# Two encoder layers with a routed expert stage: three expert pieces split earlier, the router's products in halves, the norm factors on another engine, and 36 constant turns

### What is the reference?

```python
D_MODEL, SEQ, DEPTH = 1024, 256, 2
N_EXPERTS, TOP_K, D_FF_EXPERT = 8, 2, 3584
...
for layer in range(DEPTH):
    h = rms_norm(x, attn_norm_g[layer])
    ...                                   # latent attention and differential attention
    merged = g_a * (o_a @ w_branch_a[layer]) + g_b * (o_b @ w_branch_b[layer])
    x = x + merged @ w_out[layer]
    h = rms_norm(x, ffn_norm_g[layer])
    if layer % 2 == 0:
        x = x + swiglu(h, dense_w_gate[j], dense_w_up[j], dense_w_down[j])
    else:
        x = x + moe_swiglu(h, moe_w_router[j], moe_w_gate[j], moe_w_up[j], moe_w_down[j])

def moe_swiglu(h, w_router, w_gate_e, w_up_e, w_down_e):
    t = h.reshape(b * s, d)
    logits = (t @ w_router).astype(jnp.float32)
    top_vals, top_idx = lax.top_k(logits, TOP_K)
    top_w = jax.nn.softmax(top_vals, axis=-1)
    combine = jnp.sum(jax.nn.one_hot(top_idx, N_EXPERTS) * top_w[..., None], axis=1)
    for e in range(N_EXPERTS):
        out = out + combine[:, e:e + 1] * swiglu(t, w_gate_e[e], w_up_e[e], w_down_e[e])
```

### Which lines change?

Five edits.

1. ScalarE and VectorE split the first three expert pieces (`EARLY = 3`) inside the output projection, ahead of the router. The expert's high buffers are taken in another order, so that piece 0 gets the one that the layer leaves first. Until then all splits of expert pieces came after the router.
2. The router's products run in two halves: eight matmuls on the first 512 columns, then the transposes f2 and f3, then the other eight. Both row tiles are taken in turn.
3. After the logits TensorE turns the identity matrix 36 times into the bank proj1 (`warm`).
4. The refinement of the last norm factors moves from VectorE to GpSimd, five small operations with waits between; VectorE waits for it before `sc1`.
5. VectorE's product of `x_tok` and the gain row for the first half (L2091) moves behind the last two additions to `x_tok`.

```diff
@@ TensorE
+            def warm(l, job, n):
+                bank, k = JOBS[l, job]
+                o = take(bank, k)
+                for i in range(n):
+                    m = nc.tensor.transpose(o[:, 0:P], c_("ident"), c_("ident"))
+                    if i == n - 2:
+                        m.then_inc(full[bank], 1)
+                m.then_inc(free[bank], 1)
...
             def route(l):
-                turn_x(l, "f", 2)
-                turn_x(l, "f", 3)
                 pe.wait_ge(row_in, 32)
                 o = open_(l, "logit")
+                for k in range(DB):
+                    if k == DB // 2:
+                        turn_x(l, "f", 2)
+                        turn_x(l, "f", 3)
...
+                    for t in range(TT):
...
                 m.then_inc(full["trans1"], 1)
+                settle()
+                warm(l, "warm", 36)
 
                 pe.wait_ge(sel_ready, 1)
@@ ScalarE, end of attention
+                if l == DEPTH - 1:
+                    for k in range(EARLY):
+                        act.wait_ge(hi_used, PRE - HIGH + k + 1)
+                        act.wait_ge(gran_full[k], 16)
+                        A(w_hi[k][:], w_raw[k], ACT.Copy).then_inc(gran_hi, 1)
@@ ScalarE, route and experts
-                act.wait_ge(gran_full[0], 16)
-                A(w_hi[0][:], w_raw[0], ACT.Copy).then_inc(gran_hi, 1)
+                act.wait_ge(gran_full[EARLY], 16)
+                A(w_hi[EARLY][:], w_raw[EARLY], ACT.Copy).then_inc(gran_hi, 1)
...
-                high(1, 0)
-                high(2, 0)
                 gathered(lambda bank: bank_use(bank, 0, rnd))
-                high(3, 0)
@@ VectorE, end of attention
+                first_low(0)
+                add_row(l, "o", 0, 0)
+                first_low(1)
+                add_row(l, "o", 0, 1)
+                first_low(2)
@@ VectorE, route
+                turned_32(1)
+                add_rows(l, "o", 1)
                 dve.wait_ge(row_in, 32)
                 gained(0)
-                turned_32(1)
-                add_rows(l, "o", 1)
...
-                row_factors(l, 1)
                 o = of(l, "logit")
...
+                dve.wait_ge(rsx_ready, n + 1)
                 V.tensor_tensor(sc1[:, 3], sc1[:, 3], rsx[:, n], ALU.mult).then_inc(route_exp_in, 1)
@@ VectorE, experts (first round)
-                low(0, 0)
+                low(EARLY, 0)
                 expert_weights(DEPTH - 1)
-                gathered(lambda n: along(n, rnd, 2 * EXPERTS), (0,))
-                low(1, 0)
-                gathered(lambda n: along(n, rnd, 2 * EXPERTS), (1,))
-                low(2, 0)
+                for half in range(2):
+                    gathered(lambda n: along(n, rnd, 2 * EXPERTS), (half,))
                 one_weight(0)
-                low(3, 0)
                 count_rounds(DEPTH - 1)
                 step(0, 0)
@@ GpSimd
+            n = 2 * DEPTH - 1
+            pool.wait_ge(xs_ready, n + 1)
+            m_, y, sq_ = msx[:, n], rsx[:, n], rqx[:, n]
+            G_.tensor_scalar(m_, ssx[:, n], 1.0 / D, EPS, ALU.mult, ALU.add)
+            G_.tensor_tensor(sq_, y, y, ALU.mult)
+            pool.drain()
+            G_.tensor_tensor(sq_, sq_, m_, ALU.mult)
+            pool.drain()
+            G_.tensor_scalar(sq_, sq_, -0.5, 1.5, ALU.mult, ALU.add)
+            pool.drain()
+            G_.tensor_tensor(y, y, sq_, ALU.mult)
+            pool.drain().then_inc(rsx_ready, 1)
```

More of the change, by code:

```diff
@@ L163, in bank_table @@
             put(l, "trans1", "logit")
+            put(l, "proj1", "warm")
             put(l, "proj2", "rank")
@@ L173 @@
 WS, HS = 14, 6
+EARLY = 3
 def along(k, rnd, per_rnd, e=0, per_e=0):
@@ L1557, in experts @@
                 if not first_round(rnd):
-                    high(0, 0)
-                high(1, 0)
-                high(2, 0)
+                    for k in range(EARLY):
+                        high(k, 0)
                 gathered(lambda bank: bank_use(bank, 0, rnd))
-                high(3, 0)
+                if not first_round(rnd):
+                    high(EARLY, 0)
                 step(0, 0)
```

36 lines of the change are left out of this document (22 added, 14 removed).

### What does the profiler show before the change?

How to read it: one execution, slowest core, us unless ns; L and a number is a source line. 1 busy time by engine, 2 the same in 40 slices (tenths; PEclk the granted TensorE clock), 3 DMA queues, 4 the chain that set the end, 5 groups by cost and what they waited for, 6 DMA issues and landing times.

```text
span 1765.5 us, 23496 instructions
## 1 busy us (share of the span) xinstructions
PE 1724.9 (98%) x8150; PEld 1421.5 (81%) x8150; DVE 1396.0 (79%) x1405; ACT 1172.1 (66%) x1235; POOL 43.8 (2%) x40
## 2 busy tenths in 40 slices
PE   7999999999999999989999999999999999999998
PEld 6787878888887878777888888888888888888886
DVE  7876876544577678659888888888988888888996
ACT  7665764434466567547777777777777777777773
POOL 0200000000002000000000000000000000000000
PEclk9999999999999999989999999999999999999999
DMA  7433345555454334587999999999999999999991
GB/s 286 160 128 122 117 146 188 190 191 191 156 187 163 124 117 143 190 323 277 372 375 390 369 367 384 390 374 376 371 389 376 366 385 393 369 378 370 400 378 46
DMA packets 70327, 486.27 MB, mean 275 GB/s; under 512 B 8176, under 2 KB 8432, under 8 KB 13168
## 3 DMA queue, kind: packets, MB, share of 16 engines
q1 hardware_dynamic: 67632, 475.91, 71.2%
q0 software_dynamic: 2624, 9.44, 1.4%
HBM read 479.55 MB, written 5.77 MB: 275 GB/s over the span
## 4 chain that ended last, share of the span: by engine, by line
PE 85%; DVE 7%; ACT 3%; issue 2%; DVEq 1%; DMA 1%; ACTq 0%; SPq 0%
PE ps_proj L989 11%; PE ps_proj L993 11%; PE ps_proj L992 11%; PE ps_proj L570 7%; PE ps_proj L572 6%; PE ps_proj L573 6%; PE ps_score L989 6%; PE ps_score L993 6%; PE ps_score L992 6%; DVE raw_r L1622 2%; PE ps_score L564 2%; PE ps_trans L601 2%; PE ps_ctx L564 2%; PE ps_trans L1021 1%; PE ps_score L570 1%
## 5 line engine op out<-in xcount | busy, mean ns | idle before, releaser
L2249 DVE TENSOR_TENSOR w_raw_r<-w_raw,hi 128x2048 fp32r<-128x2048 f32 x336 | 758.7, 2290 | 102.0 <-ACT hi L1510 88.1
L1510 ACT ACTIVATE hi<-w_raw 128x2048 fp32r<-128x2048 f32 x335 | 638.2, 1918 | 171.3 <-PE ps_score L989 65.2
L989 PE MATMUL ps_proj<-hi,he_hi 128*128 128x512 f32 x896 | 356.1, 397 | 0.0
L993 PE MATMUL ps_proj<-w_raw_r,he_hi 128*128 128x512 f32 x896 | 349.9, 391 | 0.0
L992 PE MATMUL ps_proj<-hi,he_lo 128*128 128x512 f32 x896 | 349.3, 390 | 0.0
L1131 ACT ACTIVATE hi<-raw 128x2048 fp32r<-128x2048 f32 (+1 forms) x114 | 215.8, 1893 | 123.2 <-PE ps_proj L572 58.8
L1622 DVE TENSOR_TENSOR raw_r<-raw,hi 128x2048 fp32r<-128x2048 f32 (+1 forms) x114 | 257.2, 2266 | 33.0 <-ACT hi L1131 26.8
L570 PE MATMUL ps_proj<-hi,hT_hi 128*128 128x512 f32 (+2 forms) x496 | 197.5, 398 | 5.7 <-DVEq L1608 3.5
L993 PEld LDWEIGHTS ps_proj<-w_raw_r,he_hi 128*128 128x128 f32 x896 | 168.2, 188 | 36.2
L989 PEld LDWEIGHTS ps_proj<-hi,he_hi 128*128 128x128 f32 x896 | 168.4, 188 | 34.7 <-issue 1.5
L992 PEld LDWEIGHTS ps_proj<-hi,he_lo 128*128 128x128 f32 x896 | 168.6, 188 | 32.8
(11 more groups left out here) (367 smaller groups left out, 1950.9 us busy)
## 6 DMA issues: line engine op xcount, KB each, us to landing
w_raw<-in_w_exp SPq DMA_DIRECT2D x336, 1024.0 KB, 6.9
raw<-in_w_pre SPq DMA_DIRECT2D x110, 1024.0 KB, 4.9
y_rows<-y_sent POOLq DMA_DIRECT2D x7, 512.0 KB, 8.8
raw<-in_w_pre SPq DMA_DIRECT2D x4, 640.0 KB, 6.0
x_tok<-in_x_rows SPq DMA_DIRECT2D x2, 512.0 KB, 5.1
raw<-in_w_pre SPq DMA_DIRECT2D x2, 512.0 KB, 5.8
h_rows<-htok SPq DMA_DIRECT2D x1, 1024.0 KB, 8.1
out_rows<-x_tok SPq DMA_DIRECT2D x4, 256.0 KB, 2.7
```

What stands on the lines that cost most here:

```text
L989: m = nc.tensor.matmul(o, a_hi, w_h, start=first, stop=False)
L993: return nc.tensor.matmul(o, a_hi, w_l, start=False, stop=last)
L1510: A(w_hi[k % HS][:], w_raw[n], ACT.Copy).then_inc(gran_hi, 1)
L2249: V.tensor_tensor(w_low[k % WS], w_raw[k % WS], w_hi[k % HS][:].bitcast(F32), ALU.subtract)\
```

### What were the times without the change?

| what | value |
|---|---|
| median of 3 runs | 1767.87 us |
| the profiled execution: its own time, its span | 1767.41 us, 1765.5 us |
| TensorE busy | 1724.9 us, 98% |
| VectorE busy | 1396.0 us, 79% |
| ScalarE busy | 1172.1 us, 66% |
| GpSimd busy | 43.8 us, 2% |
| expert pieces: VectorE low part, ScalarE high part | 2290 ns, 1918 ns each |

### What was expected?

TensorE was taken to bound the kernel, busy without a gap from 827.17 us to 1730. Gains of 0.1 (start), 0.2 (`he_lo`), 2.7 (stop) and 2.6 (clock) sum to 5.6 us: 1762.2 us median, range 1760 to 1765.8.

### Did it help?

The edit hardly moved the run time (-0.21%).

The changed kernel took 1763.65 us, the median of 10 runs (1762.28 to 1765.98), against 1767.82 us for the kernel before (10 runs, 1766.30 to 1769.52). The ratio is 0.9979, with a 95% interval of 0.9971 to 0.9987: faster by 0.21%, or 4.2 us by the medians, where the forecast had 5.6 us (a median of 1762.2). The profiled execution has a span of 1762.1 us and took 1765.33 us itself, so 3.2 us lie outside its span. Before, it was 1.9 us.

The account below looks back on a forecast made before the run.

Parts of the forecast that it names:

- Part 1, the early splits: Ahead of the first down product: TensorE's stop shrinks from 3.65 to about 0.95 us, 2.7 us gained, at no cost.
- The clock behind the stop: After TensorE's stop in the experts: the half-clock stretch of 5.85 us goes, 2.6 us gained.
- B (the stop stays long): First down product still held: half-clock loss of 2.6 us stays, stop shrinks only in part; 1765.6 to 1766, chance 0.10.
- D (no stop at all): First down product: all of VectorE's backlog goes, GpSimd takes 1.2 us; 1760.6 us, chance 0.10.
- GpSimd's refinement: Between the root and `htok`: four short operations in a row take 1.9 us with the two hand-overs, against VectorE's 1.2.
- Rival C: Refinement before `htok`: GpSimd is slow, 9.8 us, delaying TensorE's start and making the kernel slower; 1772.7 us, chance 0.05.
- The end of the logits: Router: logits end at about 782.1 us, 0.3 us earlier than before; the clock falls at 782.7.
- So the turns cost nothing and give nothing: Behind the logits: 36 turns end at 787.9 us; the gather's gain, some 1.9 us, is hidden behind `htok` and piece 3.
- The start of the experts: TensorE's first expert matmul comes at 794.2 us against 794.34, 0.1 us gained.
- Rival A: Turns behind the logits run at half clock to their end, TensorE starts 2.2 us after the forecast; 1764.4 us, chance 0.17.
- The sum: Whole kernel: 5.6 us off the profiled execution's own time of 1767.41 us, giving 1761.8, or 1762.2 as a median.

Follow-up runs that it names:

- split_only: The kernel before with only the three early splits added, all the rest of the change taken back: 1764.49 us, ratio 0.9985.
- turns_72: The changed kernel with 72 turns of the constant instead of 36: 1767.58 us, ratio 0.9999.
- no_turns: The changed kernel without the 36 turns of the constant: 1762.30 us, ratio 0.9975.

### Why was the prediction right, and where it was not?

- **Part 1, the early splits.** Right in mechanism and size. The stop shrank to 1.0 us (0.95 forecast), with ScalarE's copy of piece 5 as the next bound, as named: in the changed kernel VectorE waits 3.53 us for it. The stop with `he_lo`'s second half is 2.96 us of gain against 2.9. They cost nothing where they stand: TensorE is busy for 14.00 of 14.00 us. The prediction names no condition for that; split_only shows one, the gain product of edit 5 out of the way (0.64 us otherwise).
- **The clock behind the stop.** Right: 1.00 from 820.56 on, and 2.69 us gained against 2.6. Rivals B (the stop stays long) and D (no stop at all) are out.
- **GpSimd's refinement.** 1.9 us taken, with hand-overs; ScalarE waited 1.71 us, 0.36 us more than for VectorE. Rival C is out. `htok` came 10.5 us behind A, the forecast had 11.1.
- **The end of the logits: wrong.** "The logits end at about 782.1", 5.4 us behind A. They ended at 785.0, 6.6 us behind it. The second half runs at half clock, 3.23 us for 1.95. I had let the clock fall right behind the logits, as in the one trace that I had; it fell 3.9 us behind A in the changed kernel (782.4) and 6.0 us behind A in turns_72 (783.2), 0.7 us after the logits there, which ended 5.3 us behind A, as forecast. So the step that failed is the moment of the fall, taken from one execution.
- **"So the turns cost nothing and give nothing": half wrong.** They gave nothing, for the reason named (piece 3 is the bound, the gather's gain is hidden). But they cost 1.14 us in this trace. Begun 1.2 us late, they ended some 1.3 us late (the forecast's 787.9 is 11.2 us behind A, the ranks followed at 12.57); the ranks went out 2.2 us behind `selb`, and piece 3 on VectorE stands behind `G`, which waits for them. Where the clock falls late, the estimate above has them free, so the step may hold in other executions; no trace here shows 36 turns with a late fall.
- **The start of the experts: missed.** Forecast 0.1 us earlier, measured 0.45 us later; without turns it is 0.69 us earlier.
- **Rival A was wrong in its mechanism.** The turns did not run at half clock to their end. The Trainium skill, TensorE: Matmul & The Clock Gate, Part 4: PE-mode transpose, says that such work does not count as TensorE being busy in the same way, and that full clock does not engage for it. Here the measurement decides otherwise: the clock rose at 789.2 with nothing but turns on TensorE since 785.03, and in turns_72 at 786.6 with nothing else since 782.48.
- **The time outside the span: not foreseen.** The sum took the 1.9 us around the span as given. They became 2.8 us in the median; this goes with the refinement on GpSimd, and its cause is open.

So of 5.6 us forecast, 0.55 were lost at the start and 1.0 outside the span, and 0.15 came from the stop and the clock beyond the forecast: 4.2 us, as by the medians. That they meet so closely is in part luck, since the 0.55 hang on where the clock fell in one profiled execution. The time was within the range and the sign right, on the strength of one edit of the five and of edit 5, which keeps it free of cost.

### What carries over to other kernels?

Look for a stop of the bounding engine and follow it back along the queue of the engine that it waits for: the work that makes it late may stand there 12 us earlier, and it can be moved beside a stretch in which that engine idles; the clock lost behind the stop can be worth as much as the stop itself. Dummy work for TensorE's clock can pay only where the product behind it is the last to arrive; count it at half clock, and let it end before the wait that it stands in front of, or it becomes the wait. Ask where the clock falls in several executions before putting a price on it: one trace of each kernel can differ by that alone. Compare the time outside the span as well as the span: an edit can gain in the profile and give it back where no profile looks.

### What did the hardware show that I had not expected?

- Transposes of a constant bring TensorE's clock from half to full: 4.2 us after they began (36 turns), 4.1 us (72 turns). A gather at half clock brought it back after 4.1 us in the kernel before and 5.8 us in no_turns (787.39 to 793.2).
- The clock falls in the router at a moment that moves between executions, from inside the second half of the logits (3.07 to 3.44 us long where it fell in it, 1.95 us at full clock) to behind it: 3.5 to 6.7 us behind A. Single profiles of such a stage differ by over 1 us for that alone.
- A small GpSimd operation of 2 columns takes 0.19 to 0.20 us, as small as on VectorE (0.15 to 0.17 us); dependent ones come 0.35 us apart.
- Handing one small refinement to GpSimd goes with 1.1 us more outside the profiled span (1.8 to 2.9 us), in nearly every run.
